# The expert outputs' stores issued by ScalarE instead of GpSimd

## The edit

The function `store` and its calls leave GpSimd's program. ScalarE's loop runs three steps longer, and in step i it issues the store of tile i-3 behind its SiLU of tile i, with the same wait for VectorE's copy and the same semaphore. Source, destination, shape and number of the stores stay, as does GpSimd's final wait for them.

```diff
 @block.gpsimd
-            def store(j):
-                pool.wait_ge(y_ready, j + 1)
-                pool.dma_start(a["y_slot"][TILE_OF[j] * TW:(TILE_OF[j] + 1) * TW, :].rearrange(
-                    "t (j n) -> j t n", j=4), e.yt[j % NY]).then_inc(y_free[j % NY], 16)
...
             for i, (kind, x) in enumerate(ORDER):
...
                     load_dn(x)
-                if i >= 3:
-                    store(i - 3)
-            for j in range(NTILE - 3, NTILE):
-                store(j)
...
 @block.scalar
-            for i in range(NTILE):
-                act.wait_ge(gu_done, i + 1)
-                if i >= 1:
-                    act.wait_ge(st_done, i)
-                nc.scalar.activation(e.part, m.bank[:, i % 2, :], ACT.Copy).then_inc(part_ready, 1)
-                act.wait_ge(st_done, i + 1)
-                if i >= 2:
-                    act.wait_ge(hid_ready, i - 1)
-                nc.scalar.activation(e.sg[:, i % 2, :], m.bank[:, 4 + i % 2, 0:2 * TW], ACT.Silu
-                                     ).then_inc(silu_ready, 1)
+            for i in range(NTILE + 3):
+                if i < NTILE:
+                    act.wait_ge(gu_done, i + 1)
+                    if i >= 1:
+                        act.wait_ge(st_done, i)
+                    nc.scalar.activation(e.part, m.bank[:, i % 2, :], ACT.Copy).then_inc(part_ready, 1)
+                if 0 <= i < NTILE:
+                    act.wait_ge(st_done, i + 1)
+                    if i >= 2:
+                        act.wait_ge(hid_ready, i - 1)
+                    nc.scalar.activation(e.sg[:, i % 2, :], m.bank[:, 4 + i % 2, 0:2 * TW], ACT.Silu
+                                         ).then_inc(silu_ready, 1)
+                if i >= 3:
+                    j = i - 3
+                    act.wait_ge(y_ready, j + 1)
+                    act.dma_start(a["y_slot"][TILE_OF[j] * TW:(TILE_OF[j] + 1) * TW, :].rearrange(
+                        "t (j n) -> j t n", j=4), e.yt[j % NY]).then_inc(y_free[j % NY], 16)
```

## The computation

```python
def _hier_moe(u, w_rg, b_rg, w_re, b_re, w_gate_e, w_up_e, w_down_e):
    ut = u.reshape(-1, D_MODEL)                 # 320 tokens x 2048
    ...                                         # top-1 of 4 groups, top-2 of 8 experts, combine: weights
    hg = jnp.einsum('nd,edf->nef', ut, w_gate_e).astype(F32)
    hu = jnp.einsum('nd,edf->nef', ut, w_up_e).astype(F32)
    hid = (jax.nn.silu(hg) * hu * combine[..., None]).astype(u.dtype)
    out = jnp.einsum('nef,efd->nd', hid, w_down_e)
    return out.reshape(shp)
```

## The kernel as it stood

| | |
|---|---|
| time, median of 3 | 2657.75 us (2651.08 to 2660.73) |
| the profiled execution | 2660.73 us, span 2658.9 us |
| busy: TensorE matmul, VectorE, ScalarE, GpSimd | 82%, 17%, 9%, 4% of the span |
| expert stage, about 2065 to 2612 us of the span | 218 MB moved, DMA busy 99% |
| its SyncE queue / its GpSimd queue | 191.37 MB / 26.28 MB |

### Profiler output for the unedited kernel

How to read it: one execution, slowest core, us unless ns; L and a number is a source line. 1 busy time by engine, 2 the same in 40 slices (tenths; PEclk the granted TensorE clock), 3 DMA queues, 4 the chain that set the end, 5 groups by cost and what they waited for, 6 DMA issues and landing times. The chain is left out here.

```text
span 2658.9 us, 33661 instructions
## 1 busy us (share of the span) xinstructions
PE 2167.6 (82%) x13995; PEld 1338.4 (50%) x13995; DVE 440.2 (17%) x1051; ACT 246.2 (9%) x649; POOL 109.5 (4%) x126
## 2 busy tenths in 40 slices
PE   8999299999958999996787878899983577777781
PEld 7888167777737666663344434575322232233230
DVE  0000100003562122221121111111004010111112
ACT  0000110001210121110010001100000000000000
POOL 0000000000000000000000000000001111111111
PEclk9999699998986999997888998999996788888885
DMA  5552623332232332233999999643327899999995
GB/s 198 148 154 77 240 83 123 126 123 83 95 138 80 110 110 92 96 105 138 412 413 408 412 410 413 264 162 116 110 74 317 365 398 416 399 400 401 411 416 212
DMA packets 130943, 614.71 MB, mean 231 GB/s; under 512 B 30092, under 2 KB 34461, under 8 KB 93277
## 3 DMA queue, kind: packets, MB, share of 16 engines
q1 hardware_dynamic: 106878, 561.97, 54.7%
q0 software_dynamic: 23344, 45.60, 4.8%
q10 hardware_dynamic: 592, 5.24, 0.5%
HBM read 702.95 MB, written 39.60 MB: 279 GB/s over the span
## 5 line engine op out<-in xcount | busy, mean ns | idle before, releaser
L423 PE MATMUL bank<-ut,wring 128*128 128x320 f32 x1408 | 382.5, 433 | 0.0
L686 PE MATMUL bank<-ut,wring 128*128 128x320 f32 x1024 | 310.0, 450 | 17.9 <-ACT selmask L849 15.0
L423 PEld LDWEIGHTS bank<-ut,wring 128*128 128x128 f32 x1408 | 267.3, 191 | 110.4 <-issue 1.3
L686 PEld LDWEIGHTS bank<-ut,wring 128*128 128x128 f32 x1024 | 195.1, 197 | 96.6 <-issue 31.0
L1932 PE MATMUL bank<-wdn,par 128*32 128x512 f32 x512 | 89.7, 834 | 109.1 <-issue 107.0
L1903 PE MATMUL bank<-wgu,arena 128*32 128x512 f32 x1024 | 123.7, 623 | 9.6 <-DMA wgu<-in_w_gu 9.6
L1380 PE MATMUL bank<-wring,arena 128*128 128x512 f32 x256 | 118.4, 605 | 3.1 <-DVE arena L1417 1.6
L247 PE MATMUL bank<-arena,wring 128*128 128x256 f32 x512 | 115.7, 389 | 2.0 <-DMA arena<-in_cmp_kv 2.0
L558 DVE RECIPROCAL snew<-snew 128x320 f32<-128x320 f32 x30 | 64.5, 2149 | 313.9 <-ACT snew L527 313.9
L247 PE MATMUL bank<-zt,wring 128*128 128x256 f32 x512 | 111.8, 379 | 0.0
L247 PEld LDWEIGHTS bank<-arena,wring 128*128 128x128 f32 x512 | 99.7, 196 | 16.3 <-DMA arena<-in_cmp_kv 2.1
(11 more groups left out here) (394 smaller groups left out, 2090.5 us busy)
## 6 DMA issues: line engine op xcount, KB each, us to landing
wgu<-in_w_gu SPq DMA_DIRECT2D x128, 1024.0 KB, 16.4
wdn<-in_w_dn SPq DMA_DIRECT2D x32, 2048.0 KB, 24.6
wring<-in_w_proj SPq DMA_DIRECT2D x44, 1024.0 KB, 4.8
arena<-in_kv_k SPq DMA_DIRECT2D x64, 640.0 KB, 10.3
arena<-in_kv_v SPq DMA_DIRECT2D x64, 640.0 KB, 16.7
wring<-in_w_gate SPq DMA_DIRECT2D x32, 1024.0 KB, 5.2
wring<-in_w_merge SPq DMA_DIRECT2D x32, 1024.0 KB, 4.8
wring<-in_kv_k SPq DMA_DIRECT2D x32, 640.0 KB, 15.7
```

What stands on the lines that cost most here:

```text
L423: last = nc.tensor.matmul(m.bank[:, 2 + s % 2, 0:T], m.wring[:, s, k * P:(k + 1) * P], m.ut[:, k, :], start=(k == 0), stop=(k == KD - 1))
L686: last = nc.tensor.matmul(m.bank[:, 6 + n % 2, 0:T], m.wring[:, n % 3, k * P:(k + 1) * P], m.ut[:, k, :], start=(k == 0), stop=(k == KD - 1))
```

## Measured

Slower: a run takes 2.7% more time than it did.

| | before | after |
|---|---|---|
| time, median | 2657.57 us | 2729.11 us |
| ratio, 95% interval | | 1.0267 [1.0253, 1.0281] |
| profiled span | 2658.9 us | 2727.1 us |

A forecast was written before the change was run, and what follows sets the result against it. The prediction took DMA transfers to set the pace in the expert stage. It summed 3 us there and 4.5 us behind the last expert to 7.5 us less, so 2650 us, between 2636 and 2661 us.

The forecast's parts named there:

- The traffic bounds the stage: Expert stage: DMA transfers set the pace, engines busy throughout at 417 to 418 GB/s, TensorE about three quarters; bytes unchanged.
- only takes the stores off GpSimd's queue: Expert stage: the 52 stores of 256 KB leave the line with gathers and indirect weight loads for ScalarE's queue.
- The sum: Whole kernel: 3 us in the expert stage plus 4.5 us behind the last expert, 7.5 us or 0.3% less.
- The last store: Behind the last expert, where engines have room: about 4 us by ScalarE's issue instead of 8.53 us.
- The load of 288 KB in 2.6 us: Router's weights, through a queue GpSimd does not write: median landing time, taken as measure for the last store.
- the 4.5 us saved: Behind the last expert: the clear gain, from the last store taking about 4 us instead of 8.53 us.
- A little, 3 us: Expert stage: 3 us allowed in all for the dips in DMA traffic.
- the four dips: Expert stage: some four stretches like the one at 385 GB/s, where 33 of 418 GB/s over 40 us is 3 us.
- The later store and its issue: Expert stage: ScalarE issues store i-3 behind its SiLU of tile i, later than GpSimd; eight buffers, so nobody held up.
- The strongest way to a slower time: Expert stage: a third queue delays weight loads 0.6 us per store, 31 us, giving 2684 us; slower had chance 0.08.

## Review

### Why the prediction was wrong

The prediction was 2650 us, 7.5 us less; measured were 71.5 us more.

**The main cause.** Issued by ScalarE with the destination ordered `j t n` (4 x 32 rows of 512 columns), a store runs on only 4 of the 16 DMA engines, and always on the same four. These four then set the pace of the weight loads, which also need them, and the other twelve run dry. Shown by one edit: with the destination's order changed from `j t n` to `(t j) n` and nothing else, the stores still on ScalarE's queue, the kernel took 2637.69 us instead of 2729.11 (its expert rows land in another order). Split into four stores of 32 rows each, which leaves the result as it was, it took 2641.98 us. The trace of the slow kernel has the sign of it: in its expert stage there are dry stretches, 88.5 us in all, in which just four or five packets are under way, weights' and stores' together, at about 105 GB/s, a quarter of the 417 GB/s of a full stretch; in the kernel before that was so for 0.8 us, and in the two with the stores spread for 1.6 and 0.6 us.

The Trainium skill states the rule in "DMA: Bandwidth & Descriptors", section "Why a DMA increments its semaphore by 16 and not by 1": a transfer uses the largest number of engines, up to 16, that divides the slowest dimension of both sides, and from the hardware queues (SyncE's and ScalarE's) these are the lowest-numbered ones. By it 128 and 4 give four engines, always the same; the trace agrees as to four, with 105 of 417 GB/s in the dry stretches, and does not show their numbers.

**The size.** At a quarter of the rate, 88.5 us lose some 66 us; from the first to the last gate and up product the stage took 596.5 us instead of 524.5 in the profiled executions, 72 us more. An estimate from the load on the engines comes near it. A store of 256 KB needs 2.57 us on four engines: behind the last expert, with nothing but stores under way, they moved 102 GB/s, 25.5 per engine. The 52 stores, 13.6 MB, thus keep each of the four busy for 134 us; spread evenly over 16 engines it would be 33. That is 100 us more. In the stage before, the engines had been busy 98.1% of 547 us by the shares of the queues (not 99%) where a full stretch shows 102%, so some 21 us of room were there; 79 us is left, and 71.5 were measured. With only the even stores on ScalarE the same estimate gives 50 - 21 = 29 us, and 27.5 were measured. By it, half the stores cost less than half because of this room.

**Step by step.**
- The traffic bounds the stage, and the change leaves every byte of it: right as far as it goes. The step that failed is the next one, that the change "only takes the stores off GpSimd's queue" and puts them on another. It also changed which DMA engines carry them: on ScalarE's queue the same four each time, where the stage before kept all 16 busy. The sum had no term for it; measured, it is 71.5 us. The page before, whose share is a mean over 16 engines, can't show how a store is spread.
- The last store was to land after about 4 us instead of 8.53. Measured: 13.61 us in the changed kernel, where 1.33 MB, five stores' worth, were still to move through the same four engines. Where the stores were spread it was 7.51 us in one kernel, with a load of 2560 KB under way, and in the other 1.75 us after the last of its four issues. The load of 288 KB in 2.6 us, taken as the measure, was a single transfer of another form at another time; the 4.5 us saved did not come in the changed kernel, whose last store took 5.1 us longer.
- A little, 3 us, was to be won in the stage. In the changed kernel nothing was. (The 3 us were the price of one dip in the traffic; the four dips, at 384 to 392 GB/s where 418 is full, add up to 12 us.) Where the stores were spread evenly on ScalarE's queue, the kernels were 13 and 9 us faster than before (2637.69 and 2641.98 against 2650.8 us), so the direction was right for such a store and the 7.5 us of the sum were of that order; how much of it lies in the stage was not separated.
- The later store and its issue were to hold up nobody. Wrong in the trace: ScalarE was held in its issues for up to 17.9 us and TensorE waited 57.3 us for its copy. But this goes with the slow stores and is not the cause of the time: with both activations taken over by VectorE, ScalarE doing nothing but issue, the kernel was still 70.7 us slower with the stores on ScalarE than with them on GpSimd (2726.72 against 2656.01 us). With every second store left on GpSimd no issue took more than 1.1 us, and 27.5 us were lost all the same.
- The strongest way to a slower time, stores taking turns with the weight loads, was named with 2684 us. Its sign came out, its mechanism did not: the same rows of 2 KB took the same turns in the kernel with the other destination order, and that one was faster than before.

The trace does not name the engine of a packet. That the four are the same for every store is inferred: from weights and stores together having four or five packets under way in the dry stretches, and from the four coming out full, at 101 to 104% of the time, in every kernel with stores of this order on ScalarE's queue (all 52, half of them, ScalarE only issuing, and rows of 1 KB).

### What to carry to other kernels

When a DMA is moved from GpSimd's queue to SyncE's or ScalarE's, look at the outermost dimension of both of its sides. With 128 partitions against 4 the move cost 71.5 us here; splitting the 4 x 32 x 512 store into four of 32 x 512 was enough to turn that into a gain of 9 us. A DMA share that sat at 0.25 while loads were outstanding said here that four engines were doing the work of all; the mean share of the span did not show it. And a stall next to the changed instruction can be a symptom: taking away the engine's other work, or halving its stores, showed that here before the wrong thing was mended.

### What was not expected of the hardware

- An issue on ScalarE's queue doesn't return at once when stores are outstanding: the shortest took 0.51 us, the longest 17.9 us in the crowded stage. With the store spread by the order `(t j) n` all 52 issues took 0.33 to 0.46 us.
- The same store with the same description ran without quarter-rate stretches from GpSimd's queue: the stage before kept the engines 98.1% busy. Yet of twelve stores by GpSimd that ran apart from others none had more than four packets under way at once. It seems to use four engines too, but not the same four each time; on a fixed four, these would have been asked for 119% of the time by an estimate from the shares of the queues.
- On the same four engines 52 stores of 256 KB, 2% of the kernel's bytes, cost 2.7% of its time, as the weight loads had to wait for their share on these four.
